# Own columns copied bank by bank with the first tile's high part right behind, two own slabs together ahead of the third token tile's transposes

**Profile.** One profiled execution on the slowest core, in us unless ns is written; L12 is line 12 of the kernel. 1 busy time (PEld: TensorE's weight loads), 2 busy tenths in 40 slices (PEclk: granted clock), 3 DMA queues, 4 the chain that ended last, 5 costly groups with the idle time before them and its releaser, 6 DMA issues.

```text
span 510.5 us, 6999 instructions; the slowest of 8 cores (506.6 to 510.5 us)
## 1 busy us (share of the span) xinstructions
PE 487.3 (95%) x2560; PEld 305.2 (60%) x2560; DVE 275.3 (54%) x500; ACT 217.3 (43%) x374; POOL 79.5 (16%) x53
## 2 busy tenths in 40 slices
PE   6899999999999999999999999999999999999983
PEld 3486556666666576587764665656868853333331
DVE  2765578557873552986447737585650135533312
ACT  3724465324322823773223235964745422432311
POOL 2032111222311130420301322113000000000000
PEclk9899999999999999999999999999999999999998
DMA  7997677865558764262889995999799989999993
GB/s 179 337 337 262 197 236 219 253 238 197 190 184 292 243 207 168 82 204 63 273 255 280 330 312 182 281 343 343 265 301 322 346 267 294 327 339 338 306 332 125
DMA packets 39730, 130.78 MB, mean 256 GB/s; under 512 B 4305, under 2 KB 8657, under 8 KB 39442
## 3 DMA queue, kind: packets, MB, share of 16 engines
q1 hardware_dynamic: 35008, 125.36, 75.6%
q10 hardware_dynamic: 4690, 4.99, 3.2%
HBM read 130.07 MB, written 0.26 MB: 255 GB/s over the span
## 4 chain that ended last, share of the span: by engine, by line
PE 84%; DMA 6%; DVE 4%; ACT 3%; issue 1%; SPq 0%; DVEq 0%; ACTq 0%
PE bank L616 33%; PE bank L705 33%; DMA raw<-in_stream 4%; PE bank L629 4%; DMA h_tok<-in_x 2%; PE bank L713 2%; PE bank L820 2%; PE bank L841 2%; PE bank L875 1%; PE bank L858 1%; PE bank L831 1%; PE bank L834 1%; PE bank L843 1%; PE bank L781 1%; DVE cv L1307 1%
## 5 line engine op out<-in xcount | busy, mean ns | idle before, releaser
L584 POOL TENSOR_TENSOR w_lo<-raw,w_hi 128x1024 fp32r<-128x1024 f32 x31 | 76.6, 2473 | 272.9 <-ACT w_hi L916 272.9
L616 PE MATMUL bank<-h_hi,w_hi 128*128 128x512 f32 (+1 forms) x264 | 105.2, 398 | 1.4 <-issue 1.4
L616 PE MATMUL bank<-h_hi,w_lo 128*128 128x512 f32 (+1 forms) x264 | 101.4, 384 | 0.0
L616 PE MATMUL bank<-h_lo,w_hi 128*128 128x512 f32 (+1 forms) x264 | 101.4, 384 | 0.0
L984 ACT ACTIVATE btmp<-bank 64x512 f32<-64x512 f32 (+1 forms) x52 | 29.9, 583 | 117.7 <-PE bank L705 117.1
L705 PE MATMUL bank<-raw,own_st 128*64 128x512 f32 (+1 forms) x288 | 74.1, 603 | 0.0
L1307 DVE SCALAR_TENSOR_TENSOR cv<-xpad,cols,cv 128x512 f32<-128x512 f32 x72 | 68.1, 945 | 2.5
L616 PEld LDWEIGHTS bank<-h_hi,w_hi 128*128 128x128 f32 x264 | 49.6, 188 | 27.9 <-issue 17.8
L616 PEld LDWEIGHTS bank<-h_hi,w_lo 128*128 128x128 f32 x264 | 49.6, 188 | 10.1
L616 PEld LDWEIGHTS bank<-h_lo,w_hi 128*128 128x128 f32 x264 | 49.7, 188 | 9.3 <-issue 0.5
L1305 DVE TENSOR_SCALAR cv<-xpad,cols 128x512 f32<-128x512 f32 x24 | 15.3, 639 | 68.3 <-ACT xpad L948 63.0
(11 more groups left out here) (268 smaller groups left out, 563.5 us busy)
## 6 DMA issues: line engine op xcount, KB each, us to landing
raw<-in_stream SPq DMA_DIRECT2D x234, 512.0 KB, 10.5
h_tok<-in_x SPq DMA_DIRECT2D x4, 512.0 KB, 9.7
xt<-in_x ACTq DMA_DIRECT2D x4, 512.0 KB, 8.4
memT<-in_memT ACTq DMA_DIRECT2D x1, 1024.0 KB, 10.4
mem<-in_mem ACTq DMA_DIRECT2D x1, 1024.0 KB, 8.2
q_tok<-in_x_own ACTq DMA_DIRECT2D x1, 256.0 KB, 8.9
zg<-in_post ACTq DMA_DIRECT2D x1, 256.0 KB, 10.7
zg<-in_fpost ACTq DMA_DIRECT2D x1, 256.0 KB, 9.4
```

What stands on the lines that cost most here:

```text
L584: g.tensor_tensor(w_lo[SLOT[n]][:], raw[SLOT[n]][:], w_hi[ORDER[n] % HI_RING][:].bitcast(F32), ALU.subtract).then_inc(sem("lo_pool"), 1)
L616: last = mm(bank[use % 2][:, c], l[:, w], rr[:, k, c], start=k == 0 and j == 0, stop=k == KT - 1 and j == 2)
```

**Starting point.**

| what | before |
|---|---|
| time, median of 3 runs | 510.88 us (510.4 to 511.1) |
| the profiled execution: its own time / span of its slowest core | 512.54 us / 510.5 us (core 5) |
| spans of cores 0 to 7 | 507.3, 510.1, 506.6, 508.2, 507.8, 510.5, 508.3, 508.5 us |
| mean granted clock, cores 0 to 7 | 0.997, 0.994, 0.996, 0.997, 0.997, 0.993, 0.998, 0.996 |
| busy, core 5: PE, DVE, ACT, POOL | 95%, 54%, 43%, 16% |
| chain that ended last, core 5 | PE 84%; DMA 6%; DVE 4%; ACT 3%; issue 1% |

**Computes.**

```python
h = rmsnorm(x, norm_mix_pre[l])                 # x: 512 tokens x 1024, float32
proj = h @ w_in[l]                              # all of h for some columns, the own tokens for others
(hq, hf, hi, hog, sz, sxbc, sdt, xq, gate_logits) = jnp.split(proj, split_pts, axis=-1)
y_hg = hgrn2_mixer(hq, hf, hi, hog, ...)        # gated linear recurrence
y_ssm = mamba2_mixer(sz, sxbc, sdt, ...)        # convolution, chunked scan; "C" columns are part of sxbc
y_xa = memory_cross_attention(xq, mem_n, w_mem_kv[l])
merged = (gates[:, :, 0] * (y_hg @ w_br_hg[l]) + gates[:, :, 1] * (y_ssm @ w_br_ssm[l])
          + gates[:, :, 2] * (y_xa @ w_br_xa[l]))
x = x + rmsnorm(merged @ w_out[l], norm_mix_post[l])
g, u = jnp.split(rmsnorm(x, norm_ffn_pre[l]) @ w_ffn_up[l], 2, axis=-1)
x = x + rmsnorm((jax.nn.silu(g) * u) @ w_ffn_down[l], norm_ffn_post[l])
```

**Patch.** The slab of own product 1 is issued ahead of token tile 3 instead of behind it. PE multiplies slabs 0 and 1 after tile 1's transposes and ahead of tile 2's, where it had one slab after each of tiles 1 and 2 and two after tile 3. The two copies into own_st each announce themselves (own_half), and the high part of a bank waits for that bank's copy alone. ACT takes the high part of tile t - 1 right behind tile t's x_rs, for every t from 1, where it took tile 0's behind the third x_rs and tiles 1 and 2 behind the fourth. DVE subtracts tile 0's low part right behind the own copies and ahead of the third scaling, and tile 1's behind the third scaling.

```diff
             for t in range(TT):
                 sp.dma_start(h_tok[:, t, :], x_in[:, t, :]).then_inc(sem(f"x_in{t}"), 16)
-                if t % 2:
-                    load(t // 2)
+                if t in (1, 2):
+                    load(t - 1)
...
-                for j in slabs or range(slabs_of(kind, c)):
+                for j in range(slabs_of(kind, c)) if slabs is None else slabs:
...
                     last.then_inc(sem("x_T"), 1)
-                    if t:
-                        own_tokens("C", 0, (t - 1,))
-                own_tokens("C", 0, (TT - 1,))
+                    own_tokens("C", 0, ((), (0, 1), (2,), (3,))[t])
...
-                    for done in {2: (0,), 3: (1, 2)}.get(t, ()):
-                        high_part(done)
+                    if t:
+                        high_part(t - 1)
...
             def high_part(t):
                 act.wait_ge(sem("x_T"), t + 1)
-                act.wait_ge(sem("st_own"), 1)
                 for half in range(2):
+                    act.wait_ge(sem("own_half"), half + 1)
                     f(h_hi[:, 4 * half:4 * half + 4, t * P:(t + 1) * P],
...
                         for half in range(2):
-                            ch.did(CP(own_st[:, 4 * half:4 * half + 4, :], heads(bank[4 + half][:], 4)[:, :, 0:OWH]))
-                        ch.settle()
+                            CP(own_st[:, 4 * half:4 * half + 4, :], heads(bank[4 + half][:], 4)[:, :, 0:OWH])\
+                                .then_inc(sem("own_half"), 1)
+                        dve.wait_ge(sem("own_half"), 2)
                         dve.sem_inc(sem("st_own"), 1)
-                    if t >= 2:
-                        low_part(t - 2)
+                    if t in (1, 2):
+                        low_part(t - 1)
```

**Effect.** Change in run time: -0.3%.

| what | before | after |
|---|---|---|
| time, median of 20 runs each | 511.1 us | 509.72 us |
| ratio of the times, 95% interval | | 0.997 (0.996 to 0.998) |
| the profiled execution: its own time / span of its slowest core | 512.54 / 510.5 us | 508.06 / 506.0 us |
| first all-token product starts, earliest / mean / latest core | 22.85 / 24.32 / 26.55 us | 21.84 / 22.65 / 23.52 us |
| transposes of token tile 2 start, mean of the cores | 17.30 us | 17.44 us |

A forecast was written before the change was run, and what follows sets the result against it. PE's waits for token tiles in the first 27 us bound it: 2.4 us off cores 1 and 5, 0 to 0.3 off the rest, so the slowest core gains 2.0, counted as 1.7: 509.2 us, range 507.9 to 511.3.

The forecast's parts named there:

- two late cores: Cores 1 and 5, with the longest spans, 510.5 and 510.1 us, and a clock dip; 2.4 us expected off each.
- The idle stretch and the late cores: Ahead of tile 2's transposes: the second slab, about 1.8 us, fills PE's 2.24 us idle stretch; wait and clock dip go.
- What a fall of the clock costs: Behind core 5's idle stretch: at clock 0.61 four own products take 3.12 us against core 4's 1.93; whole dip 1.5 us.
- That those falls set the slowest core: Cores 1 and 5 lose 2.4 us; the slowest is then one that took 508.5, so 2.0 us less, 1.7 counted.
- 0 to 0.3 us on the other six cores: Gain on the cores ending at 506.6 to 508.5 us; core 4's all-token product at 23.5 to 23.8, from 23.81.
- The price of the high part ahead of the third square: Two copies of about 0.54 us precede the third square; early tiles scaled about 2.7 us later, transposes at 18.0, from 17.23.
- A late start is carried to the end: A late first all-token product, 26.39 us on core 5 against 23.81 on core 4, persists at nearly full size.
- The way to the other side: Second or third slab late, PE idles over 2 us; every core gets the 1.5 us dip plus delayed scaling: 512.3 us.

**Why the kernel is 1.4 us faster, and where the prediction was right.**

**The cause.** PE used to stand still behind the first own slab until tile 0's low part had freed the banks for tile 2's transposes: 0.83 us on a usual core, 2.24 us on a core with a late third tile. The change puts the second own slab's four products there. In the profiles tile 2's transposes start no earlier (17.44 us on average, 17.30 before), but one more slab, 1.8 us of PE's work, is done by then, and the first product over all tokens starts at 22.65 us on average instead of 24.32. With this place of the slabs alone, ACT and DVE as before, the mean span of a core (of those whose mean clock stayed above 0.98, here and below) fell by 0.84 us on one chip (507.45 to 506.61) and by 0.38 on another, where the whole change gave 0.55. Some 0.2 us of each fall may come from the choice of cores. With ACT's and DVE's new order alone it rose by 0.42, the idle stretch growing to 1.67 us. With the whole change but the old order of the loads it fell by 1.06. So the place of the slabs in PE's order is the main part, and the order of the loads is not needed for it. This is shown for the mean core; that the 1.4 us of the slowest core come from the same place is concluded from it.

**Point by point.** The prediction was 509.2 us, 1.7 below the 510.88 it started from; the measured time is 509.72 beside 511.1, 1.4 less and within its range. That the sum came out near is partly luck: it put the whole gain on two late cores, which is not borne out, and nearly nothing on the other six, which is too little.

- *The idle stretch and the late cores.* It said that the second slab fills PE's idle stretch and that the fall of the clock behind the longer stretch goes with it. In the profile after, no core waits ahead of tile 2's transposes, and none shows a fall of the clock between 14 and 33 us. Right for that profile; how often the fall still came in the timed runs, which have only each core's mean clock, is not shown, and on another chip it came behind a later wait (the last point).
- *What a fall of the clock costs.* It took 1.2 us for four own products at 0.61 and about 1.5 for the whole; in a run of the kernel before with two filler products in the idle stretch, on a core whose third tile was later still, the way from tile 2's transposes to the first all-token product took 6.64 us and not 8.21, so 1.57. The Trainium skill says in "TensorE: Matmul & The Clock Gate", Part 1, that activity is what releases the array's throttle; the traces agree, 1.00 with the filler and 0.61 without.
- *That those falls set the slowest core.* This is the term that was too large. It took 2.4 us off the two late cores, 1.5 of it for the clock, and made them the whole of the gain. With the filler products, which leave the wait and only keep the clock up, the kernel before took 0.9996 of its time (0.998 to 1.001), 0.2 us, and its slowest core averaged 509.44 us beside 509.55. The clock's share of the time is then small; it is not excluded that it is up to 1 us.
- *0 to 0.3 us on the other six cores.* Too small. On two cores with equal starts of slab 0 (14.47 us) the first all-token product starts at 23.27 instead of 23.81, 0.54 us earlier; from the mean of those six cores to the mean of the eight after it is 0.95, of which some 0.3 is that slab 0 itself started earlier (13.8 us against 14.2 on average), which the change does not touch.
- *The price of the high part ahead of the third square.* It said that early tiles are scaled about 2.7 us later and the transposes start at 18.0 instead of 17.23. The third scaling started 2.1 us later (16.62 instead of 14.48) and the transposes at 18.08: the delay was taken too large, the start right, and the second slab hides it. Without the second slab there the same order made PE wait 1.67 us, and the mean span rose by 0.42 us.
- *A late start is carried to the end.* Right for 400 us: 407.2 to 407.4 us from the first all-token product to the residual product ahead of the last projections, on all cores of both profiles. The last 30 us, in which PE waits for the stream, differed by 2.0 us between the two profiles (31.6 and 29.7 on average). Nothing ties this to the change: on one other chip they averaged 30.7 to 31.1 us in four variants, with the slabs' new place or without, and on a third 31.6 to 32.4 in the changed kernel. Of the 4.5 us between the slowest cores of the two profiles, 2.9 are the earlier start (26.39 less 23.52) and the rest this last stretch.
- *The way to the other side* was a late second or third slab with a fall of the clock. It is real: on another chip one core of the changed kernel waited 1.97 us for the third slab, ran at a granted clock of 0.65, and began its first all-token product at 26.32 us; the gain of the mean core was 0.55 us there. It did not outweigh the rest on the mean core.

What stays open: why the mean core's first all-token product starts 1.7 us earlier in the profiles while the mean spans of the experiments fell by 0.4 to 1.1; whether the slowest core gains on another chip than the first; and the split between the filled stretch and ACT's and DVE's order. Their order adds 0.17 us to the slabs' place on the one chip where both were run, less than the intervals.

**What to carry to other kernels.**

Where an engine waits for a buffer to be freed, look for work that is already fed and does not need that buffer, and put it ahead of the wait: the wait need not get shorter for the time to fall. An order that frees the buffer earlier can lose by itself, as the 0.42 us here, if it delays the next input of the same engine; measure the two parts apart. And do not take the difference of two profiles for the gain: here it was three times the difference of the medians. Nor is a gain of 0.3% on one chip a gain on the next.

**What the runs showed of the hardware.**

- The granted clock fell behind idle stretches of 2.24 and 2.06 us before and of 1.97 us in the profile of the changed kernel on another chip, and not behind one of 1.81 us that two filler products preceded, nor behind 1.67 on eight cores. Behind the fall four own products took 2.66 to 3.40 us instead of 1.9.
- The square of the third token tile, the fourth transfer issued, waits for that transfer. It started between 11.2 and 13.8 us over the cores of the profile before, at 14.6 on one core of the kernel with the filler, and at 14.7 on two cores with the slabs' place alone. The same order of issue landed up to 2.6 us apart within one profile. In the changed kernel the eighth transfer (the third slab) made PE wait on two of eight cores on one chip and on six of eight on another.
